# Turning the rows with a diagonal matrix of the tokens' norms

## The diff under test

The rows are no longer scaled. VectorE scales the rows of the identity instead: `scaled[:, t, :]` is the 128x128 identity with row p times token p's `rstd`. Where a norm is awaited, `turn_x` issues a matmul of the unscaled rows with that diagonal matrix in place of a transpose; without a norm it issues the transpose as before. The source is `mixn` at n3 (the rows times `g_final`), and `x` at n4 and n5. The diagonal matrices lie in the second half of `mt2`.

```diff
--- before.py
+++ after.py
@@ -472,6 +472,7 @@
         qmT = pj(4 * T).rearrange("p (k t) -> p k t", k=4)
         kmT = pj(4 * T).rearrange("p (k t) -> p k t", k=4)
 
+        scaled = mt2[:, 512:512 + TT * P].rearrange("p (t n) -> p t n", t=TT)
         silu = [sbuf3[:, 2 * b:2 * b + 2, :].rearrange("p b n -> p (b n)") for b in range(2)]
 
 
@@ -1472,8 +1473,11 @@
                     i = first + h
                     for m in range(2):
                         k = 2 * h + m
-                        o = nc.tensor.transpose(G(i)[:, m * T + t * P:m * T + t * P + P],
-                                                src[:, t, k * P:k * P + P], ident)
+                        d, rows_ = G(i)[:, m * T + t * P:m * T + t * P + P], src[:, t, k * P:k * P + P]
+                        if normed is None:
+                            o = nc.tensor.transpose(d, rows_, ident)
+                        else:
+                            o = mm(d, rows_, scaled[:, t, :])
                     if t == TT - 1:
                         ready(o, l)
 
@@ -1663,7 +1667,7 @@
                 expert(e)
 
 
-            turn_x(AT["n3_0"], xn3, normed=n_xn, at=2)
+            turn_x(AT["n3_0"], mixn, normed=n_xn, at=2)
 
             def unit2(n):
                 pe.wait_ge(w2_ready[n % RING], landed2(n))
@@ -1807,7 +1811,7 @@
                         x_, need = k_exp, l * NJ3 + (j + 1)
                     turn(j, job3(j, l), x_, need, k_p, l * NT3 + TURN3[j], k_t, sbuf3)
 
-                turn_x(LAT["n4_0"], mix, l, n3_xn, l * 4)
+                turn_x(LAT["n4_0"], x, l, n3_xn, l * 4)
                 win = ("qa0", "ka0", "va0", "qb0", "kb0", "vb0", "qc0", "kc0", "vc0", "cq")
                 done = set()
                 for kind, n, *rest in PLAN3:
@@ -1871,7 +1875,7 @@
                 for h in range(4):
                     rows3(LAT[f"wo3_{h}"], 2, f"wo3_{h}", (mixR[:, 0], mixR[:, 1]), l,
                           first=LAT["mix0"] if h == 0 else None)
-                turn_x(LAT["n5_0"], mix, l, n3_xn, l * 4 + 2)
+                turn_x(LAT["n5_0"], x, l, n3_xn, l * 4 + 2)
                 for i in range(22):
                     cols3(LAT[f"gu{i}"], 2, f"gu{i}", xs, l, first=LAT["n5_0"] if i == 0 else None)
                 for q in range(4):
@@ -2155,7 +2159,7 @@
                 v.tensor_tensor(mixn[:, t, :], x[:, t, :], gbc, ALU.mult).then_inc(xg_done, 1)
             for t in range(TT):
                 dve.wait_ge(x3_both, t + 1)
-                v.tensor_scalar(xn3[:, t, :], mixn[:, t, :], rboth[:, t:t + 1], None, ALU.mult).then_inc(n_xn, 1)
+                v.tensor_scalar(scaled[:, t, :], ident, rboth[:, t:t + 1], None, ALU.mult).then_inc(n_xn, 1)
             low = Low(dve, 1)
             low.ahead(-1)
             low_rows(AT["n3_0"], vec2[:, 0:8], 0)
@@ -2339,7 +2343,7 @@
                     dve.wait_ge(in_fin, 16)
                 dve.wait_ge(n3_rstd, n * 3 + t + 1)
                 if n < LAYERS:
-                    v.tensor_scalar(mix[:, t, :], x[:, t, :], rstd[:, t:t + 1], None, ALU.mult).then_inc(n3_xn, 1)
+                    v.tensor_scalar(scaled[:, t, :], ident, rstd[:, t:t + 1], None, ALU.mult).then_inc(n3_xn, 1)
                 else:
                     v.scalar_tensor_tensor(x[:, t, :], x[:, t, :], rstd[:, t:t + 1], gbc, ALU.mult,
                                            ALU.mult).then_inc(y_out, 1)
```

## What the kernel has to compute

```python
def rms_norm(x, g):
    y = x * lax.rsqrt(jnp.mean(x * x, axis=-1, keepdims=True) + RMS_EPS)
    return y * g

x = rms_norm(x, g_final)                       # end of block 1
u = rms_norm_2(x, norm_pre); proj = u @ w_in   # block 2 (boundary n3)
...
for l in range(2):                             # block 3
    h = rms_norm_3(x, attn_norm[l])            # boundary n4
    proj = h @ w_in[l]
    ...                                        # four attentions -> mix
    x = x + mix @ w_o[l]
    h = rms_norm_3(x, ffn_norm[l])             # boundary n5
    x = x + (silu(h @ w_gate[l]) * (h @ w_up[l])) @ w_down[l]
```

## Where the time went without the edit

| what | before |
|---|---|
| median of three executions | 2204.26 us |
| the profiled execution, its time and its span | 2204.55 us, 2202.8 us |
| TensorE busy, matmuls | 1738.9 us (79%), 13392 records |
| VectorE busy | 802.5 us (36%) |
| ScalarE busy | 637.9 us (29%) |
| transposes of `turn_x` (L1475) | 144 records, 31.5 us busy, 37.6 us idle ahead of them |
| one L1475 record, least / median / most | 272 / 421 / 476 ns |
| granted TensorE clock, 1840 to 1850 us and 1999 to 2008 us | 0.52 and 0.81 |
| row scalings L2158, L2342, L2501 | 2, 4 and 4 records of about 0.75 us |

### Its profile

How to read it: one execution, slowest core, us unless ns; L and a number is a source line. 1 busy time by engine, 2 the same in 40 slices (tenths; PEclk the granted TensorE clock), 3 DMA queues, 4 the chain that set the end, 5 groups by cost and what they waited for, 6 DMA issues and landing times.

```text
span 2202.8 us, 32667 instructions
## 1 busy us (share of the span) xinstructions
PE 1738.9 (79%) x13392; PEld 1261.2 (57%) x13392; DVE 802.5 (36%) x1579; ACT 637.9 (29%) x1128; POOL 79.6 (4%) x133
## 2 busy tenths in 40 slices
PE   6999966565665666656555899879989998999998
PEld 3789921111121221112111799878879987989996
DVE  3364621111101111111100657665655545565553
ACT  2334310000000000000000456635644334654333
POOL 2000010000000000000000200100100000000000
PEclk8999977888878777787878899999989999989999
DMA  9886779999999999999999653316164544145540
GB/s 350 296 286 231 287 286 428 428 429 428 428 428 429 428 428 428 429 429 428 428 428 421 213 192 116 96 68 225 26 224 154 191 164 148 40 154 163 190 167 26
DMA packets 152998, 613.54 MB, mean 279 GB/s; under 512 B 8816, under 2 KB 62138, under 8 KB 128312
## 3 DMA queue, kind: packets, MB, share of 16 engines
q1 hardware_dynamic: 148928, 604.47, 69.7%
q0 software_dynamic: 3200, 7.14, 1.1%
q10 hardware_dynamic: 760, 0.39, 0.1%
HBM read 610.88 MB, written 5.03 MB: 280 GB/s over the span
## 4 chain that ended last, share of the span: by engine, by line
PE 51%; DMA 38%; DVE 5%; issue 3%; ACT 2%; DVEq 1%; POOL 1%; SPq 0%; ACTq 0%; POOLq 0%
PE psum L1393 49%; DMA ring<-in_w_down_e 18%; DMA ring<-in_w_up_e 18%; DVE ring_r L685 2%; PE psum L1475 1%; DMA ring<-in_w_in 1%; DMA x<-in_x 1%; PE psum L1721 1%; ACT arena L1046 0%; DVE arena L2271 0%; ACT ring_r L676 0%; DVEq L2265 0%; POOL stat L924 0%; DVE arena L2405 0%; POOL stat L927 0%
## 5 line engine op out<-in xcount | busy, mean ns | idle before, releaser
L1393 PE MATMUL psum<-ring,arena 128*32 128x512 f32 (+2 forms) x4314 | 534.3, 639 | 281.0 <-DMA ring<-in_w_up_e 129.5
L1393 PE MATMUL psum<-xR_r,ring_r 128*128 128x256 f32 x4416 | 561.4, 287 | 5.4 <-DVE xR_r L1931 3.4
L1393 PEld LDWEIGHTS psum<-xR_r,ring_r 128*128 128x128 f32 x4416 | 540.7, 193 | 16.7 <-issue 9.5
L1393 PEld LDWEIGHTS psum<-ring,arena 128*32 128x32 f32 x4314 | 153.7, 133 | 627.9 <-DMA ring<-in_w_up_e 209.6
L685 DVE TENSOR_TENSOR ring_r<-ring,ring_r 128x1024 fp32r<-128x1024 f32 (+2 forms) x332 | 377.7, 1173 | 255.1 <-ACT ring_r L676 254.7
L676 ACT CAST ring_r<-ring 128x1024 fp32r<-128x1024 f32 (+2 forms) x332 | 319.2, 1006 | 441.3 <-PE psum L1393 421.2
L1393 PE MATMUL psum<-arena 128*128 128x256 f32 (+7 forms) x1270 | 193.6, 387 | 26.4 <-DVE arena L2148 9.9
L2145 DVE TENSOR_TENSOR arena<-arena,psum 128x512 f32<-128x512 f32 x16 | 16.9, 1054 | 474.1 <-PE psum L1393 474.1
L1393 PE MATMUL psum<-ring_r,xR_r 128*128 128x256 f32 (+3 forms) x1344 | 176.5, 289 | 10.6 <-DVE xR_r L1909 6.1
L1393 PEld LDWEIGHTS psum<-ring_r,xR_r 128*128 128x128 f32 x1344 | 166.8, 195 | 14.2 <-issue 5.0
L1393 PE MATMUL psum<-ring_r,arena_r 128*128 128x512 f32 (+1 forms) x912 | 170.6, 349 | 2.1 <-DVE mt L2509 2.1
(11 more groups left out here) (242 smaller groups left out, 941.2 us busy)
## 6 DMA issues: line engine op xcount, KB each, us to landing
ring<-in_w_gate_e SPq DMA_DIRECT2D x64, 2048.0 KB, 25.9
ring<-in_w_down_e SPq DMA_DIRECT2D x63, 2048.0 KB, 26.4
ring<-in_w_up_e SPq DMA_DIRECT2D x62, 2048.0 KB, 24.8
ring<-in_w_in SPq DMA_DIRECT2D x30, 2048.0 KB, 12.3
ring<-in_w_ada SPq DMA_DIRECT2D x12, 2048.0 KB, 9.6
ring<-in_w_gate SPq DMA_DIRECT2D x22, 1024.0 KB, 5.5
ring<-in_w_up SPq DMA_DIRECT2D x22, 1024.0 KB, 8.5
ring<-in_w_down SPq DMA_DIRECT2D x10, 2048.0 KB, 7.8
```

Source lines behind the costliest of these rows:

```text
L1393: return nc.tensor.matmul(o, l, r, start=s, stop=e)
```

## Timing with the edit

The kernel needs nearly the same time, 0.3% less.

The changed kernel takes 2198.99 us (median of 17 runs), the kernel before in runs of the same kind 2204.77 us (17 runs): a ratio of 0.997, 95% interval 0.996 to 0.9981. It is faster by 0.3%.

The account below looks back on a forecast made before the run. Where the change acts, TensorE was taken to set the order. The terms 2 x 1.7 + 1.3 - 0.7 gave some +4 us, less about 1 us for an earlier clock: +3, so 2207.3 us, range 2202.8 to 2212.0.

Parts of the forecast that it names:

- A real float32 product is two records, a transpose one, so 16 steps become 32: TensorE's turning at each boundary: 16 turns become 32 steps, up to 3.3 us more, nearer 1.7 if the clock rises.
- The scaling of 128x128 at 0.15 us: VectorE at each boundary: estimated time of one 128x128 scaling, in place of passes over 128x1024, two taking 1.41 us.
- The start 0.6 us earlier: Each boundary: TensorE's turning starts 0.6 us earlier, as only the first VectorE pass was on the path.
- The two norms before the MLP pay 1.1 to 2.7 us each: The two boundaries behind the output projection: nothing else is late, so longer turning costs +1.1 to +2.7 us each.
- n4 of the first layer and the boundary to block 2 give -0.5 to +0.5 each: Layer 3's first-pass entry and the second block: longer turning hides, shorter scaling may return half a microsecond; -0.5 to +0.5 each.
- the longer turning hide behind VectorE's low halves: First-pass entry and second block: TensorE waits afterwards for low halves, running 1.0 us or more past the next products' start.
- The entry of the second pass pays 1 to 2 us: The loop's second-pass entry: the change costs about +1 to +2 us there.
- The earlier clock gives back about 1 us in all: Whole sum: the busier TensorE gains about 1 us from an earlier clock, taking some +4 us to +3.
- The sum itself: All boundaries: 2 x 1.7 + 1.3 - 0.7, some +4 us, less about 1 us for the clock: +3 us.
- Its -0.7: Term of -0.7 us in the sum 2 x 1.7 + 1.3 - 0.7.
- The strongest way to the other side, 2201.3 us by the clock and the shorter scaling: Every boundary gains, 5 x 0.6 = 3 us, by early clock and 1.2 us off VectorE's path; no separate chance given.

## Looking back

### Why the prediction was wrong

The prediction said 3 us slower; the change made the kernel 5.8 us faster (2198.99 against 2204.77 us). The main cause is that TensorE spends less time at the low level of its clock. From the first root of the norm ahead of block 2 (n3) on, that time is 41.2 us in the changed kernel and 75.3 us before, and in one trace of each the changed kernel is 9.5 us shorter from there on. The tail of the second layer's attentions, in which nothing was changed, took 2.87 us less, with a mean clock of 0.88 in place of 0.52 in 14 us of it. What the low clock costs is shown by two traces with the same code from n3 to the end of block 2, the change and the kernel with n3 alone changed: 3.4 us more of it at one spot made the same 64 TensorE records take 1.6 us longer, and over the stretch 19.9 us at the low clock in place of 13.9 went with 265.35 us in place of 262.62.

Why TensorE is at the low clock for less time is shown in part. Three parts of the change were tried apart; the kernels with short scalings and transposes leave the norm out of the five boundaries:

- The short scalings alone gave nothing: low time 75.5 us, ratio 1.0005 (0.9996 to 1.0014).
- The change's 16 extra records ahead of block 3's loop moved the loop's code, and a stop of TensorE of 4.93 us with no named cause, behind the fourth record of the second pass, went away. With 16 extra transposes elsewhere ahead of the loop and nothing else, the stop is gone too, the low time is 65.2 us and the ratio 0.9993 (0.9981 to 1.0004). With the short scalings as well it is 67.7 us and 0.9984 (0.9974 to 0.9995), and the trace from the first root on is 5.1 us shorter.
- Doubled steps on top of these two, as transposes issued twice and with no real product at all, gave all of the gain: 41.1 us, 2197.42 us, ratio 0.9966 (0.9953 to 0.9978), the trace 9.3 us shorter.
- Doubled steps without the rest gave less or nothing. With the change in block 3 alone, where the code ahead isn't moved, the stop stays and the ratio is 1.001 (0.9996 to 1.0025). With long scalings and moved code it is 0.9991 (0.998 to 1.0003).

At n3 the effect of the doubled steps on the clock is plain: in the four traces that have them there the clock rose 6.2 to 7.1 us behind the root, and in five of the six with single transposes 13.1 to 14.1 us behind it. In the sixth it rose at 6.5 us, after a low stretch that had begun 14 us earlier than in the kernel before, and fell again.

Point by point:

- **A real float32 product is two records, a transpose one, so 16 steps become 32: right.** The change has 160 records for its 80 products, and 13472 records in all for 13392.
- **The scaling of 128x128 at 0.15 us: under-sized.** One alone took 0.29 us, two in a row 0.48 us together. The start 0.6 us earlier came out at 0.46 (TensorE began 0.35 us behind the scaling's start, 0.81 before).
- **The two norms before the MLP pay 1.1 to 2.7 us each: right in kind, at the low end and just below it.** From root to root their stretches took 0.97 and 1.30 us more.
- **n4 of the first layer and the boundary to block 2 give -0.5 to +0.5 each: within it for the first, wrong for the second.** The first gained 0.34 us; two kernels whose code for this norm is that of before took 2.3 and 2.4 us more in this stretch, so its place in the range may be luck. The stretch from the boundary to block 2 through block 2 gained 3.73 us. The prediction let the longer turning hide behind VectorE's low halves and stopped there; the turning also brought the clock up. In 8 us at the same distance behind that norm's root the granted clock was 0.87 in place of 0.50. Of the 3.73 us, though, the kernel with n3 alone changed gave only 1.00, with the same code there.
- **The entry of the second pass pays 1 to 2 us: wrong in sign.** It gained 3.45 us. The prediction doesn't reckon with the stop of 4.93 us ahead of the last twelve transposes. The trace of the kernel before names no engine for it, which was the hint that it might belong to the code's place. Moved code and short scalings with single transposes gain the same 3.5 us.
- **The earlier clock gives back about 1 us in all: the step that failed.** The term had no row behind it and was mis-sized most. The low time fell by 34.1 us. The tails of the attentions, in which nothing was changed, gained 1.32 and 2.87 us, and n3 with block 2 gained 3.73 us. The prediction looked at the clock inside the boundaries only.
- **The sum itself.** Its -0.7 stands for two boundaries given as -0.5 to +0.5 each, whose middle is 0; at 0 the forecast would have been 0.7 us further off.
- **The strongest way to the other side, 2201.3 us by the clock and the shorter scaling: the right direction**, given too small a chance and too small a size. Of its two reasons the clock holds; the shorter scaling alone gained nothing.

What stays open: how the gain splits between the doubled steps, the moved code and where the clock's low stretches happen to fall. From single to doubled transposes, both with moved code and short scalings, the ratio goes from 0.9984 to 0.9966, with intervals that just overlap and the extra records in another place. Doubled steps with short scalings and without moved code at all five boundaries were not tried. Nor do the runs say why long scalings spoil the doubled steps (0.9991, low 50.8 us) when the two differ by under a microsecond per boundary. Low time alone doesn't order the kernels either: with block 3 alone changed it is 61.1 us and nothing is gained from the first root on, with the moved code alone it is 65.2 us and 4.0 us are gained. The tails of the attentions gained 2.1 and 2.9 us with the moved code alone, so their gain isn't tied to the boundaries. And the first 1216 to 1219 us, the same code in all kernels, scatter by 3.6 us from trace to trace.

### What to carry to other kernels

Where TensorE comes out of a wait at the low clock and short steps follow, more work on it at that spot can shorten the whole, though here it did so clearly only together with two other shifts: compare the time at the low clock over the whole run, not the boundary's own microseconds, and take more than one trace, since one code gave 13.9 and 19.9 us of it in the same stretch. An idle gap in a loop's second pass that names no releaser should be tried against the code's place first, by adding a few harmless instructions ahead of the loop, before its end or its stay is credited to the change under study. A change of some 0.3% in such a kernel should have a control with the same number of records and one that only moves the code.

### What the runs showed of the hardware that was not expected

- Transposes bring the clock up as real products do: in the 8 us behind the norm, 32 of them gave a mean clock of 0.88, 32 records of real products 0.87, and 16 transposes 0.50 (0.71 in one kernel, whose low stretch had begun 14 us earlier). With the 32 transposes the clock was 0.50 for their first 5.63 us and 0.98 in the microsecond that followed, before any other TensorE work.
- Sixteen more records ahead of a loop removed a stop of 4.9 us at the loop's second pass. Without them the stop came behind four records, whether these were four transposes or two real products.
- Two traces of one kernel agree behind the first root to the hundredth in sum (982.08 us), with the same lengths of all low stretches, though the first part differed by 1.75 us. Two traces of another kernel's code, the same from the first root through block 2, differ there by 2.73 us and by 6.0 us of low clock.
